# Five small matmul jobs of a one-core hybrid block are issued next to a neighbouring job

## The chip, the cores and the metric

The kernel runs on one core of a Trainium2 chip. The time is the device time of one execution in microseconds (us). Before the change three executions took 463.74, 463.78 and 463.91 us, median 463.78 us. One more execution was profiled: it took 463.29 us, and the span from its first to its last profiled instruction is 461.6 us.

PE is TensorE (PEld its weight loads), DVE is VectorE, ACT is ScalarE, POOL is GpSimd and SP is SyncE.

## The reference, cut to what matters

One transformer block on a sequence of 256 tokens of width 1024: one input projection, three token mixers with four heads of 128 each, a gated merge, an output projection and a feed-forward part.

```python
proj = rms_norm(x, pre_mix_norm) @ w_in
hq, hf, hi, hg, mq, mk, mv, dq, dkv, iq, ik, iw, gates = split(proj)
y_a = hgrn2_mixer(hq, hf, hi, hg, ...)         # gated recurrence, chunks of 64 tokens
y_b = moba_attention(mq, mk, mv, bias_b)       # causal attention
y_c = dsa_attention(dq, c_kv, ..., bias_c, n_keep=64)   # attention to 64 chosen keys
merged = g0 * (y_a @ w_a) + g1 * (y_b @ w_b) + g2 * (y_c @ w_c)
x = x + rms_norm(merged @ w_out)
gate, up = split(rms_norm(x) @ w_ffn_in)
x = x + rms_norm((silu(gate) * up) @ w_ffn_out)
```

The recurrence is computed as a lower triangular matrix of scores for each head: a diagonal part and levels of width 1, 2, 4, ... 64 and, across the two token tiles, 128. That matrix times the values `hi` gives the recurrence's outputs.

## The kernel before, in words

**Weights.** All weights come as one stream of 152 units (u0 to u151), each two tiles of 128 input features by (mostly) 512 columns. SP loads a unit into `raw` (L456), a ring of 10. ACT rounds it into `wh` (L514, "high", a ring of 6), and DVE subtracts to get the rest `wl` (L843, "low"). PE multiplies each unit with both halves of the activations, in 12 matmuls of 512 columns (L1450) or, where the result is wanted by feature, in 24 of 256 (L1444). On DVE `low_until(n)` and on ACT `high_until(n)` do all units up to n at that place of their program; on PE `units(n)` does. Every engine runs its list in the order in which the code is written; semaphores alone tie the lists together.

**Jobs.** Beside the units PE does some 70 small jobs in plain float32 (each such matmul shows as two records in the trace): transposes, attention logits (`dl0`-`dl2` and `ml0`-`ml2`, L1620), attention values (`dO0`, `dO1`, `mO0`, `mO1`, L1632 and L1633), the recurrence's diagonal (`diag`, L1647), its levels (`L1` to `L64`, L1660 and L1664), its last level `L128` (L1700), its outputs (`ho0`, `ho1`, L1715 to L1718). `diag` and the levels use 32 or 64 of the array's columns; logits, values, `L128` and the outputs use all 128 by 128.

**Banks.** Units write PSUM banks 0 to 3, jobs banks 4 to 7 in turn, by their place in the list `JOBS`: job number m gets bank 4 + m mod 4. `begin(name)` on PE waits until the job four places earlier has been read out of that bank. So `dl2` waits for the reading of `diag`, `ml1` of `dO0`, `ml2` of `dO1`, `ho0` of `L128`, `ho1` of `ml0`, and the transposes `mP0` to `mP3` of `ml1`, `ml2`, `ho0` and `ho1`. `JOBS` itself is not changed.

**Who reads them.** DVE: `diagonal()` (L989) reads `diag`, `level(i)` reads the levels, `logits` (L1049) reads the logits, `y_low` (L1078) reads the values after ACT has made `yh` of them (L663), a copy (L1094) reads `L128`. In DVE's list `y_low` of `dO0` and `dO1`, the copy of `L128`, `low_until(44)` (two units), `logits` of `m` and its maxima stand in this order. `ho0` and `ho1` are read by ACT's squares (L719) and at last by DVE (L1124), behind `low_until(48)`. On ACT there stand in order: the sigmoid of the block `hg` (L713, after u41), high of u46, the exponentials (L647), high of u47, the squares (L719), `normalise` (L678), high of u48.

Of the kernel before, what the change touches and what calls it, by code (L numbers as in the profile page):

```python
# [36 lines left out]
P = 128  # L37
# [86 lines left out]
STRIP = 32  # L124
# [48 lines left out]
def build_block(nc, w_stream, x_in, cols_in, eye_in, levels_in, hot_in, rel_in,  # L173
                hg_norm, post_mix, pre_ffn, post_ffn, out):
    ctx = ExitStack()
    with ctx:
# [36 lines left out]
        hqT = sb("hqT", [P, H, S], stack=early)  # L213
        iqT = hqT
        kT = sb("kT", [P, H, S], stack=early)
# [77 lines left out]
        s = {n: sem(n) for n in names}  # L293
# [32 lines left out]
        def after_block(eng, name):  # L326

            eng.wait_ge(*block_read(name, TT - 1))
# [491 lines left out]
        def _(dve):  # L820
# [17 lines left out]
            def low_until(u_end):  # L838

                while next_unit[0] <= min(u_end, len(UNITS) - 1):  # L840
                    u = next_unit[0]
                    dve.wait_ge(high_done, u + 1 - EARLY)
                    did(dve.tensor_tensor(wl[:, u % RING, place(u)], raw[:, u % RING, place(u)],  # L843
                                          wh[:, u % SPLIT, place(u)].bitcast(F32), ALU.subtract), low_done, u + 1 - EARLY)
                    next_unit[0] += 1
# [67 lines left out]
            ps = wait_job(dve, "rel")  # L913
# [11 lines left out]
            ps = wait_job(dve, "ckvT")  # L925
# [29 lines left out]
            ps = wait_job(dve, "ikT")  # L955
# [29 lines left out]
            def diagonal():  # L985

                eye_s = strips[:, N_MASKS:].rearrange("p (o k) -> p o k", o=1).to_broadcast([P, H * TT, STRIP])
                ps = wait_job(dve, "diag")
                did(dve.tensor_tensor(near[:], heads(ps[:, 0:H * S // NSTRIP], H * TT), eye_s, ALU.mult), *job_read("diag"))  # L989

            def level(i):
                w = LEVELS[i]
                ps = wait_job(dve, f"L{w}")
                if w in IN_STRIP:
                    settle()
                    g = STRIP // (2 * w)
                    mask = lvl3[:, i, :].rearrange("p (o g k) -> p o g k", o=1, k=w).to_broadcast([P, H * TT, g, w])
                    upper = near[:].rearrange("p c (g two k) -> p c g two k", two=2, k=w)[:, :, :, 1, :]
                    src = ps[:, 0:H * TT * HALF_STRIP].rearrange("p (c g k) -> p c g k", c=H * TT, k=w)
                    did(dve.copy_predicated(upper, mask, src), *job_read(f"L{w}"))  # L1000
                    return
                if w == STRIP:
                    dve.wait_ge(tri_zeroed, 1)
                for j in range(0, P, 2 * w):
                    src = ps[j:j + w, 0:H * TT * w].rearrange("p (h t k) -> p h t k", h=H, t=TT)
                    ins = dve.tensor_copy(tri4[j:j + w, :, 0:3:2, j + w:j + 2 * w], src)
                    if j + 2 * w < P:
                        did(ins)
                did(ins, *job_read(f"L{w}"))

            dve.wait_ge(s["score_ready"], 2)
            for r in range(NKEEP // 8):
                src = score if r == 0 else work
                for t, (a, z) in enumerate(((0, P), (P, TW))):
                    if r:
                        settle()
                    did(dve.max(top8[:, t], src[:, a:z]))
                    settle()
                    did(dve.match_replace(work[:, a:z], top8[:, t], src[:, a:z], TAKEN))
                if r in (1, 2, 5):  # L1020
                    low_until(22 + r)
                if r == 4:

                    dve.wait_ge(gates_scaled, H)
                    did(dve.tensor_scalar(pre[:], pre[:], TINY, None, ALU.max), s["gates_ready"], 1)
                    low_until(26)
                if r == 6:
                    low_until(27)
                    diagonal()
            low_until(28)  # L1030
            level(0)
            low_until(29)
            settle()
# [59 lines left out]
            ps = wait_job(dve, "L128")  # L1093
# [7 lines left out]
            for t in range(TT):  # L1101
                ps = wait_block(dve, "hg", t)
# [16 lines left out]
            for t in range(TT):  # L1119
                ps = wait_job(dve, f"ho{t}")  # L1120
                for h in range(H):
                    settle()

                    ins = dve.scalar_tensor_tensor(out=stage[:, 1, t, h * P:(h + 1) * P], in0=ps[:, h * P:(h + 1) * P],  # L1124
                                                   scalar=stat(O_RS + H * t + h), in1=gw[:, t, h * P:(h + 1) * P], op0=ALU.mult, op1=ALU.mult)
# [7 lines left out]
            for r in range(NSTRIP):  # L1133
                ps = wait_job(dve, f"yaT{r}")
# [98 lines left out]
            for t in range(TT):  # L1233
                ps = wait_block(dve, "fgu", t)
# [3 lines left out]
            ps = wait_job(dve, "row")  # L1238
# [24 lines left out]
            for j in range(CHUNKS):  # L1263
                low_until(LAST_UNIT[f"fg{j}"] + 3)
                gate(j)
                if j == 0:
                    low_until(LAST_UNIT["fg0"] + 4)
                    ps = wait_job(dve, "fT")
# [9 lines left out]
            for c in range(2):  # L1278
                for t in range(TT):
                    sl = slice(c * 512, (c + 1) * 512)  # L1280
                    ps = wait_block(dve, f"down{c}", t)
# [111 lines left out]
        def _(pe):  # L1393
# [3 lines left out]
            def begin(name):  # L1397

                assert JOBS[next_job[0]] == name, (JOBS[next_job[0]], name)
                next_job[0] += 1  # L1400
                b, n = job_bank(name)
                if n:
                    pe.wait_ge(bank_read[b], n)
                return bank[b]

            def end(name, ins):
                ins.then_inc(bank_full[job_bank(name)[0]], 1)
# [50 lines left out]
            def units(u_end):  # L1458

                while next_unit[0] <= u_end:  # L1460
                    for t in range(TT):
                        products(next_unit[0], t)
                    next_unit[0] += 1
# [89 lines left out]
            ps = begin("rel")  # L1553
# [14 lines left out]
            for i in range(2):  # L1568
                ps = begin(f"kc{i}")
                for k in range(2):  # L1570
                    h = 2 * i + k
                    for r in range(RT):
                        for w_, c_ in ((wh, ckvh), (wl, ckvh), (wh, ckvl)):
                            at = SHIFT + r * HW + h * P
                            ins = pe.matmul(ps[:, k * S:(k + 1) * S], w_[:, u % (SPLIT if w_ is wh else RING), at:at + P], c_[:, r, :],  # L1575
                                            start=r == 0 and w_ is wh and c_ is ckvh, stop=r == RT - 1 and c_ is ckvl)
# [3 lines left out]
            for t in range(TT):  # L1580
                ps = begin(f"vc{t}")
                for r in range(RT):
                    for c_, w_ in ((ckvh, wh), (ckvh, wl), (ckvl, wh)):
                        ins = pe.matmul(ps[:], c_[:, r, t * P:(t + 1) * P], w_[:, u % (SPLIT if w_ is wh else RING), r * HW:(r + 1) * HW],  # L1584
                                        start=r == 0 and w_ is wh and c_ is ckvh, stop=r == RT - 1 and c_ is ckvl)
# [8 lines left out]
            for i in range(0, 6, 2):  # L1594
# [3 lines left out]
                t, n = INDEXER[i][0], len(INDEXER[i][1])  # L1598
                w = 512 // n
                for k in range(n):  # L1600
                    for ps, (_, its_heads) in zip(pair, INDEXER[i:i + 2]):
                        h = its_heads[k]
                        b = DI * (h % 2)
                        ins = pe.matmul(ps[:, k * w:(k + 1) * w], iqT[b:b + DI, h // 2, t * P:(t + 1) * P], ikT[b:b + DI, 0:w], start=True, stop=True)  # L1604
# [33 lines left out]

            tokens_of = [(h * TT + t, h, t) for h in range(H) for t in range(TT)]

            after_block(pe, "hq")
            pe.wait_ge(s["gates_ready"], 1)
            ps = begin("diag")
            for c, h, t in tokens_of:
                for j in range(0, P, STRIP):
                    at = slice(t * P + j, t * P + j + STRIP)
                    ins = pe.matmul(ps[j:j + STRIP, c * STRIP:(c + 1) * STRIP], kT[:, h, at], hqT[:, h, at], start=True, stop=True)  # L1647
            end("diag", ins)

            def level(i):  # L1650

                pe.wait_ge(s["level_built"], i + 1)
                w = LEVELS[i]
                ps = begin(f"L{w}")
                for c, h, t in tokens_of:
                    if w in IN_STRIP:
                        for j in range(0, P, STRIP):
                            at = slice(t * P + j, t * P + j + STRIP)
                            upper = qp[:, h, at].rearrange("p (g two k) -> p g two k", two=2, k=w)[:, :, 1, :]
                            ins = pe.matmul(ps[j:j + STRIP, c * HALF_STRIP:(c + 1) * HALF_STRIP], kT[:, h, at], upper, start=True, stop=True)  # L1660
                    else:
                        for j in range(0, P, 2 * w):
                            a = t * P + j
                            ins = pe.matmul(ps[j:j + w, c * w:(c + 1) * w], kT[:, h, a:a + w], qp[:, h, a + w:a + 2 * w], start=True, stop=True)  # L1664
                end(f"L{w}", ins)

            units(26)
            level(0)
            units(27)
            after_block(pe, "dq")  # L1670
            after_job(pe, "kc1")
            logits("d")
# [15 lines left out]
            prob_transposes("d")  # L1688
            units(38)
            level(6)  # L1690
            units(39)
            after_job(pe, "dP3")
            after_job(pe, "vc1")
            values("d", vc)
            units(40)

            pe.wait_ge(s["level_built"], len(LEVELS) + 1)
            ps = begin("L128")
            for h in range(H):
                ins = pe.matmul(ps[:, h * P:(h + 1) * P], kT[:, h, 0:P], qp[:, h, P:S], start=True, stop=True)  # L1700
            end("L128", ins)
            units(41)
            after_block(pe, "mq")
            after_job(pe, "mkT3")
            logits("m")
            units(43)
            after_job(pe, "L128")
            pe.wait_ge(tri_near, NSTRIP)
            after_block(pe, "hi")
# [148 lines left out]
```

## Time and profile before

| what | value |
|---|---|
| median of three executions | 463.78 us (463.74 to 463.91) |
| profiled execution, its own time | 463.29 us |
| its span | 461.6 us |
| PE busy | 454.1 us, 98% of the span |
| DVE busy | 301.5 us, 65% |
| ACT busy | 248.9 us, 54% |
| POOL busy | 49.1 us, 11% |

Busy time on PE counts from the start of a matmul to its modelled end, and matmuls overlap; start-to-start distances tell more. In the chain of waits each piece starts where the one before ends, so its pieces add up without overlap; in the timeline each row has its own start. The two clocks of one event can differ by up to 0.3 us, so a difference is always taken within one view.

### The profile page before, as it was taken

How to read it: one execution, taken by the hardware profiler on the slowest of the kernel's cores; microseconds unless marked ns; L12 is line 12 of the kernel's file. 1: busy time of each engine (PE TensorE's matmuls, PEld its weight loads, DVE VectorE, ACT ScalarE, POOL GpSimd, SP SyncE). 2: the span in 40 equal slices, each digit the busy share in tenths (PEclk: the TensorE clock that was granted, in tenths of full speed). 3: DMA queues.
4: the chain of work that ended last, by engine and by line, in shares of the span. 5: the costliest groups of instructions: out<-in, count | busy, mean ns of one | idle time of the engine just before them, and what ended most of it. 6: DMA issues, size and time to landing. Idle time of an engine off the chain costs nothing.

```text
span 461.6 us, 8038 instructions
## 1 busy us (share of the span) xinstructions
PE 454.1 (98%) x3318; PEld 400.3 (87%) x3318; DVE 301.5 (65%) x403; ACT 248.9 (54%) x370; POOL 49.1 (11%) x50
## 2 busy tenths in 40 slices
PE   8999999999999999999999999999999999999994
PEld 7799798987788888888888888999999999888883
DVE  4657689898628746577449797866565665743532
ACT  5768369338485955526443462855544554433410
POOL 2301002456630100000000000100000000000000
PEclk9999999999999999999999999999999999999999
DMA  8997665545434464569565544666666656766202
GB/s 296 398 296 221 187 172 179 173 130 159 148 125 135 140 183 136 184 186 322 190 210 186 184 168 148 216 192 189 188 191 207 192 187 188 247 200 186 89 0 91
DMA packets 26024, 85.60 MB, mean 185 GB/s; under 512 B 3171, under 2 KB 4740, under 8 KB 25988
## 3 DMA queue, kind: packets, MB, share of 16 engines
q1 hardware_dynamic: 25268, 84.31, 57.4%
q10 hardware_dynamic: 720, 0.79, 0.5%
q8 instruction: 26, 0.43, 0.4%
q14 instruction: 10, 0.08, 0.1%
HBM read 83.84 MB, written 1.25 MB: 184 GB/s over the span
## 4 chain that ended last, share of the span: by engine, by line
PE 97%; DVE 1%; DMA 1%; SPq 0%; ACT 0%; issue 0%; DVEq 0%
PE bank L1450 56%; PE bank L1444 31%; PE bank L1476 1%; PE bank L1620 1%; PE bank L1485 1%; DMA raw<-w_stream 1%; PE bank L1632 1%; PE bank L1660 1%; PE bank L1604 1%; PE bank L1584 1%; PE bank L1575 1%; PE bank L1521 1%; PE bank L1523 0%; PE bank L1526 0%; PE bank L1633 0%; PE bank L1664 0%
## 5 line engine op out<-in xcount | busy, mean ns | idle before, releaser
L843 DVE TENSOR_TENSOR wl<-raw,wh 128x1024 fp32r<-128x1024 f32 (+1 forms) x150 | 185.0, 1267 | 44.3 <-ACT wh L514 44.0
L514 ACT ACTIVATE wh<-raw 128x1024 fp32r<-128x1024 f32 (+1 forms) x150 | 153.5, 1049 | 83.7 <-PE bank L1450 42.0
L1444 PE MATMUL bank<-hTh,wh 128*128 128x256 f32 x416 | 116.2, 279 | 0.0
L1444 PE MATMUL bank<-hTl,wh 128*128 128x256 f32 x416 | 115.1, 277 | 0.0
L1444 PE MATMUL bank<-hTh,wl 128*128 128x256 f32 x416 | 115.1, 277 | 0.0
L1450 PE MATMUL bank<-wh,hTh 128*128 128x512 f32 (+1 forms) x216 | 85.4, 395 | 0.2 <-DVE wl L843 0.2
L1450 PE MATMUL bank<-wh,hTl 128*128 128x512 f32 (+1 forms) x216 | 83.0, 384 | 0.0
L1450 PE MATMUL bank<-wl,hTh 128*128 128x512 f32 (+1 forms) x216 | 83.0, 384 | 0.0
L1444 PEld LDWEIGHTS bank<-hTh,wh 128*128 128x128 f32 x416 | 78.1, 188 | 0.5 <-issue 0.3
L1444 PEld LDWEIGHTS bank<-hTh,wl 128*128 128x128 f32 x416 | 78.2, 188 | 0.1
L1444 PEld LDWEIGHTS bank<-hTl,wh 128*128 128x128 f32 x416 | 78.2, 188 | 0.0
L1450 PEld LDWEIGHTS bank<-wh,hTh 128*128 128x128 f32 x216 | 40.5, 188 | 9.0 <-issue 1.4
L1450 PEld LDWEIGHTS bank<-wh,hTl 128*128 128x128 f32 x216 | 40.6, 188 | 8.1
L1450 PEld LDWEIGHTS bank<-wl,hTh 128*128 128x128 f32 x216 | 40.6, 188 | 7.2
L1450 PE MATMUL bank<-wh,fTh 128*128 128x512 f32 x88 | 34.2, 389 | 0.0
L1450 PE MATMUL bank<-wl,fTh 128*128 128x512 f32 x88 | 34.2, 389 | 0.0
L1450 PE MATMUL bank<-wh,fTl 128*128 128x512 f32 x88 | 34.2, 389 | 0.0
L1379 POOL TENSOR_TENSOR st<-st 128x1 f32<-128x1 f32 x4 | 2.2, 554 | 284.1 <-DVE st L1286 166.6
L1254 DVE TENSOR_TENSOR fa<-bank,fg 128x512 f32<-128x512 f32 x10 | 6.9, 692 | 23.4 <-PE bank L1444 23.4
L1450 PEld LDWEIGHTS bank<-wl,fTh 128*128 128x128 f32 x88 | 16.5, 188 | 3.4
L1450 PEld LDWEIGHTS bank<-wh,fTl 128*128 128x128 f32 x88 | 16.5, 188 | 3.4
L1450 PEld LDWEIGHTS bank<-wh,fTh 128*128 128x128 f32 x88 | 16.5, 188 | 3.4
(227 smaller groups left out, 528.7 us busy)
## 6 DMA issues: line engine op xcount, KB each, us to landing
raw<-w_stream SPq DMA_DIRECT2D x146, 512.0 KB, 4.1
raw<-w_stream SPq DMA_DIRECT2D x4, 328.0 KB, 6.5
x<-x_in SPq DMA_DIRECT2D x4, 256.0 KB, 4.2
raw<-w_stream SPq DMA_DIRECT2D x4, 256.0 KB, 4.3
bias<-bias_scratch SPq DMA_DIRECT2D x8, 128.0 KB, 4.8
x<-x_in SPq DMA_DIRECT2D x1, 1024.0 KB, 5.7
out<-mo SPq DMA_DIRECT2D x3, 256.0 KB, 2.0
post<-post_mix ACTq DMA_DIRECT2D x1, 512.0 KB, 9.8
```

Source lines behind the costliest of these rows:

```text
L514: did(act.activation(wh[:, u % SPLIT, place(u)], raw[:, u % RING, place(u)], ACT.Copy), high_done, u + 1 - EARLY)
L843: did(dve.tensor_tensor(wl[:, u % RING, place(u)], raw[:, u % RING, place(u)], wh[:, u % SPLIT, place(u)].bitcast(F32), ALU.subtract), low ...
L1254: did(dve.tensor_tensor(fa[:, j % 2, t], ps[:], fg[:, j % 2, t], ALU.mult), *block_read(f"fu{j}", t))
L1444: ins = pe.matmul(bank[bk][:, i * S:(i + 1) * S], w_[:, k, h * P:(h + 1) * P], x_[:, kt, :], start=first, stop=final, skip_group_check=True)
L1450: ins = pe.matmul(bank[bk][:, 0:w], lhs[:, kt, t * P:(t + 1) * P], rhs[:, k], start=first, stop=final)
L1476: ins = pe.transpose(ps[:, i * P:(i + 1) * P], src, eye[:])
L1485: ins = pe.transpose(ps[:, m * STRIP:(m + 1) * STRIP], src[rows], eye[rows, rows])
L1521: pe.matmul(banks[t], hTh[:, k, at], high, start=k == 0, stop=False)
L1575: ins = pe.matmul(ps[:, k * S:(k + 1) * S], w_[:, u % (SPLIT if w_ is wh else RING), at:at + P], c_[:, r, :], start=r == 0 and w_ is wh an ...
L1584: ins = pe.matmul(ps[:], c_[:, r, t * P:(t + 1) * P], w_[:, u % (SPLIT if w_ is wh else RING), r * HW:(r + 1) * HW], start=r == 0 and w_ i ...
L1604: ins = pe.matmul(ps[:, k * w:(k + 1) * w], iqT[b:b + DI, h // 2, t * P:(t + 1) * P], ikT[b:b + DI, 0:w], start=True, stop=True)
L1620: ins = pe.matmul(ps[:, k * w:(k + 1) * w], qT[:, h, t * P:(t + 1) * P], kcT[:, h, 0:w], start=True, stop=True)
```

## The change: what it does

On PE the job `diag` moves from behind u24 to directly ahead of `L1`, behind u26, and u27 moves from between `L1` and the logits `d` to behind them. Further on, the values `d` (`dO0`, `dO1`) move behind u40, and u41, u42 and u43 move from between `L128`, the logits `m` and the outputs to behind the outputs. On DVE `diagonal()` moves from behind the seventh round of the top-key search to behind the low half of u28. ACT's, POOL's and SP's lists stay.

```diff
@@ vector engine
                 if r == 6:
                     low_until(27)
-                    diagonal()
             low_until(28)
+            diagonal()
             level(0)
@@ tensor engine
-            after_block(pe, "hq")
-            pe.wait_ge(s["gates_ready"], 1)
-            ps = begin("diag")
...
-            end("diag", ins)
 
             units(26)
+            after_block(pe, "hq")
+            pe.wait_ge(s["gates_ready"], 1)
+            ps = begin("diag")
...
+            end("diag", ins)
             level(0)
-            units(27)
             after_block(pe, "dq")
             after_job(pe, "kc1")
             logits("d")
...
             level(6)
-            units(39)
+            units(40)
             after_job(pe, "dP3")
             after_job(pe, "vc1")
             values("d", vc)
-            units(40)
 
             pe.wait_ge(s["level_built"], len(LEVELS) + 1)
...
-            units(41)
             after_block(pe, "mq")
             after_job(pe, "mkT3")
             logits("m")
-            units(43)
             after_job(pe, "L128")
```

The first place on PE, before. L1647 is `diag`, L1660 here is `L1`, L1620 the logits `d`; the L1450 behind `diag` is u25, the L1444 behind `L1` is u27.

```order
L1647 MATMUL bank<-hqT,kT 32x32 [waits bank_read5,gates_ready,bank_read1]
L1647 MATMUL bank<-hqT,kT 32x32 x31
L1450 MATMUL bank<-wh,hTh 128x512 [waits low_done]
...
L1444 MATMUL bank<-hTl,wh 128x256
L1660 MATMUL bank<-qp,kT 32x16 [waits bank_read6,level_built]
L1660 MATMUL bank<-qp,kT 32x16 x31
L1444 MATMUL bank<-hTh,wh 128x256 [waits low_done]
...
L1620 MATMUL bank<-kcT,qT 128x128 [waits bank_read7,bank_read5,bank_read1]
L1620 MATMUL bank<-kcT,qT 128x128 x3
```

The same place now; `diag` has become L1666 and `L1` L1652.

```order
L1444 MATMUL bank<-hTl,wh 128x256
L1666 MATMUL bank<-hqT,kT 32x32 [waits bank_read5,gates_ready,bank_read1]
L1666 MATMUL bank<-hqT,kT 32x32 x31
L1652 MATMUL bank<-qp,kT 32x16 [waits bank_read6,level_built]
L1652 MATMUL bank<-qp,kT 32x16 x31
L1620 MATMUL bank<-kcT,qT 128x128 [waits bank_read7,bank_read5,bank_read1]
L1620 MATMUL bank<-kcT,qT 128x128 x3
L1620 MATMUL bank<-kcT,qT 128x256 [waits bank_read4]
L1620 MATMUL bank<-kcT,qT 128x256
L1620 MATMUL bank<-kcT,qT 128x256 [waits bank_read5]
L1620 MATMUL bank<-kcT,qT 128x256
L1444 MATMUL bank<-hTh,wh 128x256 [waits low_done]
```

`diag`, `L1` and the logits now stand in one row, and the last logits matmuls (`bank_read5`, the bank of `diag`) waits for the reading of a job of the same row.

The second place on PE, before: the end of the values `d` (L1633), `L128` (L1700), the logits `m` (L1620) and the outputs (L1715, L1717), with u40, u41, u42 and u43 between them.

```order
L1633 MATMUL bank<-probT,vc 128x128
L1450 MATMUL bank<-wh,hTh 128x512 [waits low_done]
...
L1700 MATMUL bank<-qp,kT 128x128 [waits bank_read6,level_built]
L1700 MATMUL bank<-qp,kT 128x128 x3
L1450 MATMUL bank<-wh,hTh 128x512 [waits low_done]
...
L1620 MATMUL bank<-kcT,qT 128x128 [waits bank_read7,bank_read5,bank_read1]
...
L1450 MATMUL bank<-wh,hTh 128x512 [waits bank_read0,low_done]
...
L1715 MATMUL bank<-x,tri 128x128 [waits bank_read3,bank_read6,tri_near]
L1715 MATMUL bank<-x,tri 128x128 x3
L1717 MATMUL bank<-x,tri 128x128 [waits bank_read7]
```

The same place now; `L128` has become L1698 and the outputs L1711 and L1713.

```order
L1633 MATMUL bank<-probT,vc 128x128
L1698 MATMUL bank<-qp,kT 128x128 [waits bank_read6,level_built]
L1698 MATMUL bank<-qp,kT 128x128 x3
L1620 MATMUL bank<-kcT,qT 128x128 [waits bank_read7,bank_read5,bank_read1]
L1620 MATMUL bank<-kcT,qT 128x128 x3
L1620 MATMUL bank<-kcT,qT 128x256 [waits bank_read4]
L1620 MATMUL bank<-kcT,qT 128x256
L1620 MATMUL bank<-kcT,qT 128x256 [waits bank_read5]
L1620 MATMUL bank<-kcT,qT 128x256
L1711 MATMUL bank<-x,tri 128x128 [waits bank_read3,bank_read6,tri_near]
L1711 MATMUL bank<-x,tri 128x128 x3
L1713 MATMUL bank<-x,tri 128x128 [waits bank_read7]
```

The four jobs stand in one row with no unit between them, and the waits for banks 4, 5, 6 and 7 are for jobs of this row.

On DVE `diagonal()` (L989) moves behind the last two rounds of the search and behind the low half of u28 (L843).

```order
 L1019 MATCH_REPLACE work<-top,work 128x256
+L1017 MAX top<-work 128x8
+L1019 MATCH_REPLACE work<-top,work 128x128
+L1017 MAX top<-work 128x8
+L1019 MATCH_REPLACE work<-top,work 128x256
+L843 TENSOR_TENSOR wl<-raw,wh 128x1024
 L989 TENSOR_TENSOR near<-bank,strips 128x256
```

Nothing else moves on DVE: the reading of the values, of `L128` and of the logits `m`, with two low halves between them, stays as it was.

## Rows read from the trace of the kernel before

**Rows 1.** PE's waits: line waited for, total us, times, longest.
```profile
PE bank L1450 <- DVE wl L843: 0.2, 1, 0.2
```
**Rows 2.** The chain of waits, first place: start us, us, what.
```profile
79.56 0.69 PE bank L1647 x51
80.25 2.94 PE bank L1450 x12
...
86.68 2.94 PE bank L1444 x24
89.62 2.62 PE bank L1620 x16
92.24 2.83 PE bank L1444 x24
...
206.76 51.90 PE bank L1450 x228
...
291.87 5.65 PE bank L1444 x48
```
**Rows 3.** PE's timeline around `diag`: start us, us, engine, line, operation.
```profile
79.17 0.39 PE L1450 MATMUL bank<-wh,hTl 128*128 128x512 f32 x1
79.49 0.76 PE L1647 MATMUL bank<-hqT,kT 128*32 128x32 f32 x64
```
**Rows 4.** DVE's timeline, first place: the low half of u28.
```profile
84.44 1.22 DVE L843 TENSOR_TENSOR wl<-raw,wh 128x1024 fp32r<-128x1024 f32 x1
```
**Rows 5.** The chain of waits, second place.
```profile
132.73 0.43 PE bank L1632 x2
...
135.35 2.75 PE bank L1450 x12
138.10 0.89 PE bank L1700 x8
...
141.75 2.62 PE bank L1620 x16
...
149.87 0.89 PE bank L1715 x8
```
**Rows 6.** PE's timeline, second place: values `d`, u41, u44, `mP`.
```profile
132.57 0.60 PE L1632 MATMUL bank<-probT,vc 128*128 128x256 f32 x2
...
138.75 0.48 PE L1450 MATMUL bank<-wh,hTh 128*128 128x512 f32 x1
...
152.30 0.47 PE L1450 MATMUL bank<-wh,hTh 128*128 128x512 f32 x1
...
163.40 0.94 PE L1485 MATMUL bank<-eye,prob 32*128 32x32 f32 x48
```
**Rows 7.** DVE's timeline, second place; in brackets the idle time before.
```profile
136.09 0.69 DVE L1078 TENSOR_TENSOR yl<-bank,yh 128x512 fp32r<-128x512 f32 x1 [0.62 <-ACT yh L663]
139.04 0.69 DVE L1094 COPY tri<-bank 128x512 f32<-128x512 f32 x1 [2.25 <-PE bank L1700]
139.64 2.35 DVE L843 TENSOR_TENSOR wl<-raw,wh 128x1024 fp32r<-128x1024 f32 x2
142.68 2.48 DVE L1049 SCALAR_TENSOR_TENSOR prob<-bank,st,bias 128x512 f32<-128x512 f32 x3 [0.69 <-PE bank L1620]
...
158.38 3.13 DVE L1124 SCALAR_TENSOR_TENSOR stage<-bank,st,x 128x128 f32<-128x128 f32 x8
```
**Rows 8.** ACT's timeline, second place.
```profile
141.79 0.69 ACT L713 ACTIVATE x<-bank,st 128x512 f32<-128x512 f32 x1 [0.68 <-PE bank L1450]
...
147.04 0.40 ACT L647 ACTIVATE prob<-prob,st 128x128 f32<-128x128 f32 x1 [2.32 <-DVE st L1054]
...
152.58 0.69 ACT L719 ACTIVATE tmp<-bank,st 128x512 f32<-128x512 f32 x1 [0.39 <-PE bank L1718]
...
155.94 2.00 ACT L514 ACTIVATE wh<-raw 128x1024 fp32r<-128x1024 f32 x2
```
**Rows 9.** Stretch after the last matmul: us, PE, PEld, DVE, ACT, POOL busy, granted clock, DMA.
```profile
457.00:459.00 2.00, 0.00 (x0) 0.00 (x0) 1.90 (x4) 0.00 (x0) 0.53 (x1) 1.00 0.00 0
```

More of the change, by code:

```diff
@@ L1639, in _ @@
             tokens_of = [(h * TT + t, h, t) for h in range(H) for t in range(TT)]
-            after_block(pe, "hq")
-            pe.wait_ge(s["gates_ready"], 1)
-            ps = begin("diag")
[L1644 to L1647, printed above, removed]
-            end("diag", ins)
             def level(i):
@@ L1667, in _ @@
             units(26)
+            after_block(pe, "hq")
+            pe.wait_ge(s["gates_ready"], 1)
+            ps = begin("diag")
+            for c, h, t in tokens_of:
+                for j in range(0, P, STRIP):
+                    at = slice(t * P + j, t * P + j + STRIP)
+                    ins = pe.matmul(ps[j:j + STRIP, c * STRIP:(c + 1) * STRIP], kT[:, h, at], hqT[:, h, at], start=True, stop=True)
+            end("diag", ins)
             level(0)
-            units(27)
             after_block(pe, "dq")
```

## The prediction, made before the changed kernel had run

> **What bounds the kernel now.** I read PE's waits first. There are three, all in the first 17 us, and the last and smallest is the 0.2 us of [rows 1]; after that PE waits for nobody. So every microsecond that PE works is a microsecond of the end time, and every new wait of PE is a loss that nothing gives back. The chain of waits says the same: from one piece to the next it stays on PE all through the two stretches of the change [rows 2, 5]. A change that only reorders PE's list can therefore win in one way, by cheaper joints between pieces of PE work, and lose in one way, by making PE arrive at a wait too early. I priced the joints in the chain and in PE's timeline, and then followed DVE and ACT through their own timelines to see whether they are ready when PE now comes [rows 4, 7, 8].
>
> **First place, the joints of the diagonal.** A unit of 12 matmuls takes 51.90/228 x 12 = 2.73 us where nothing is in between [rows 2]. Behind `diag` it takes 2.94 us: leaving a job that uses 32 columns costs 0.21 us, beside the job's own 0.69 us [rows 2]. Entering one costs 0.32 - 0.23 = 0.09 us: 0.32 us between the last matmul of u24 and the first of `diag`, where matmuls of 512 columns otherwise follow at 0.23 us [rows 3, 2]; this is within the 0.69 us. With `diag` directly ahead of `L1`, a job of the same shape, one entry and one exit go: -0.09 - 0.21 = -0.30 us.
>
> Against that stands what becomes of u27 and the logits. Before, `L1` was left into u27 (2.94 us), then came the logits (2.62) and u28 (2.83), together 8.39 us [rows 2]. Now `L1` is left into the logits. The trace shows no exit from 32 columns into a full-width float32 job. Its bounds are 0 and 0.21 us; I take 0.21, because the nearest row, the exit into u25, has that, and what is left is the same. Behind the logits u27 and u28 follow as 48 matmuls of 256 columns. The trace has such 48 behind a full-width float32 job, and they took 5.65 us [rows 2]. So 2.62 + 0.21 + 5.65 = 8.48 us, 0.09 us more than before. First place together: -0.30 + 0.09 = about -0.2 us; with a free exit -0.4.
>
> The Trainium skill, page "TensorEngine Tiling (Array Packing)", section "Key Properties", says that a change of the tiling mode drains the engine, and a change of tile alone does not. By that rule the exit into the logits is a full one, and the sum stays at the 0.21 us taken; were it free the sum would be 0.2 us lower.
>
> Does PE meet a wait here? `dl2` takes the bank of `diag`, so it needs DVE's `diagonal()`. `diag` now starts at 79.56 + 2.73 + 2.83 = 85.1 and ends at 85.7 us (u26 keeps a price like that of u28). On DVE the low half of u28, at 84.44 for 1.22 us before [rows 4], comes some 0.4 us earlier, without `diagonal()` ahead of it, so DVE is free at 85.3 and has read the bank by about 86.3. PE comes to `dl2` after `diag`, `L1` (0.7), the exit and two thirds of the logits (1.75): 88.3 us. Two microseconds to spare; I price this edit's waits at nothing. If that cover were gone PE would stand for at most the same DVE step, 1.2 us. The other users of the moved parts have more room: POOL's first level needs `L1`, which comes 0.2 us earlier.
>
> **Second place, the joints.** Values, `L128`, logits and outputs all use the full array. A unit behind one of them takes 2.75 us [rows 5] instead of 2.73, and entering costs under 0.01 us. Three such joints go: about -0.1 us, bounds 0 and -0.15.
>
> **Second place, the waits.** Let V be the first matmul of the values. Without waits PE goes through them in 135.35 - 132.73 = 2.62 us, `L128` 0.89, the logits 2.62, `ho0` 0.89 [rows 5], and comes to `ho1` at V + 7.02. Its bank is that of `ml0`, which DVE has to read first. DVE's list is unchanged: `y_low` of `dO1`, copy of `L128`, two low halves, then `ml0`. `y_low` of `dO1` started at 136.09 - 132.57 = V + 3.52 [rows 6, 7], held by ACT's copy and so by PE; this stays. Before, DVE idled 2.25 us for `L128` and 0.69 us for the logits [rows 7]. Both idle times go, because PE is now ahead: copy of `L128` at V + 3.52 + 0.60 (0.60 is the step from 139.04 to 139.64), low halves at V + 4.72, done 2.35 us later at V + 7.07, the first third of the 2.48 us of logits done at V + 7.90 [rows 7]. DVE starts an instruction about 0.1 us before the last one's recorded end, which takes 0.1 off; waking PE puts about 0.1 on. First new wait: 7.90 - 7.02 = 0.88, I take 0.85 us, range 0.7 to 1.1. Behind the waiting `ho1` PE holds `ho1` and then u41; nobody else's lateness is helped by it. The banks before it are in time: `dO0` is read long before `ml1`, `dO1` at V + 4.2 before `ml2` at V + 5.3, `L128` at V + 4.8 before `ho0` at V + 6.1.
>
> Let T be the first matmul of u41, now behind the outputs. The next job, `mP`, needs the bank of `ho1`, and DVE reads that (L1124) at the end of a long chain which starts when the block `hg`, finished by u41, is there. Before, u41 stood ahead of the logits and the outputs; now it stands behind them, and the chain has only u42 to u47 to hide behind. ACT takes the second tile of `hg` at 141.79 - 138.75 = T + 3.04 [rows 6, 8]. From there to the high half of u48 it took 155.94 - 141.79 = 14.15 us, of which it idled 2.32 us for DVE's maxima and 0.39 us for `ho1` [rows 8]; both go, because the outputs are done before u41 begins, and DVE's logits end by V + 9.6, with the two steps of the maxima after them, while ACT is through with `hg` only at T + 3.7, which is V + 13 (T is V + 7.02 + 0.85 and two more thirds of the outputs, 1.78). So 11.44 us stay. The high half of u48 to DVE's L1124 took 158.38 - 155.94 = 2.44 us, L1124 itself 3.13 us [rows 7, 8]. Sum: T + 3.04 + 11.44 + 2.44 + 3.13 = T + 20.05. PE from T to `mP`: u44 to u47 took 163.40 - 152.30 = 11.10 us behind the outputs [rows 6], and three more units 3 x 2.73 = 8.19: T + 19.29. Second new wait: 0.76 us, with the waking 0.85, range 0.6 to 1.1. Behind it on PE stand `mP`, u48, u49 and the values `m`; the low half of u49 comes right behind L1124 and has some two microseconds to spare, and ACT's reading of `mP` follows `mP` as before.
>
> The Trainium skill, same page, section "PSUM Bottleneck", says that a faster run of TensorE does not make the reading of PSUM faster, which may then become the limit. Here no run gets faster, yet jobs without units between them arrive faster, and by that rule each would wait for its reader. By the rows three of the four reused banks are free in time, and the sum holds only the one at `ho1`.
>
> **Sum.** -0.30 + 0.09 - 0.10 + 0.85 + 0.85 = +1.4 us. On the profiled execution: span 461.6 to 463.0, own time 463.29 to 464.7 us. The median of the runs lies 0.49 us above that execution, so I forecast 463.78 + 1.4 = 465.2 us. With the bounds of the joints (-0.57 to -0.2) and of the waits (1.3 to 2.2) the likeliest case runs from 464.5 to 465.8 us.
>
> **Rivals.**
> (a) Not slower: the readers are in time and only the joints count. It would need the bank of `ml0` free before V + 7.02 and that of `ho1` before T + 19.29; from those points on each microsecond of lateness counts in full. Both free gives 463.78 - 0.3 = 463.5 us. For it: each miss is under 0.9 us at the end of a chain of 7.9 and 20 us, so errors of a tenth in the chain would remove it. Against: the chains are sums of recorded rows with their idle time taken out, and order is fixed.
> (b) Only one of the two waits comes: 463.78 - 0.3 + 0.85 = 464.3 us. For the second wait speaks the least, since its chain is the longest.
> (c) PE's clock falls while it waits. After a fall a matmul would last twice as long until the clock returns; the level granted in the profile is 1.00, the 2.4 GHz. [...] Against: in the 2 us after the kernel's end in which PE does nothing the granted clock is still 1.00 [rows 9], and the waits here are half as long.
> (d) A third wait, at `dl2` (price up to 1.2 us) or at a unit whose low half is late: about 466.3 us. Against: the two microseconds worked out above.
> (e) The joints are worth much more than shown. To be faster by 0.93 us the four joints would have to give three times their rows and both waits be absent.
>
> **How the numbers follow.** 0.2% of 463.78 is 0.93 us, so faster is under 462.85 and slower is over 464.71; that is what a measurement of this kernel can tell from no change. Chances: the forecast 0.60, of which some 0.06 falls under 464.71; (a) 0.08; (b) 0.17; (c) 0.03; (d) 0.10; (e) 0.02. Faster 0.02, same 0.06 + 0.08 + 0.17 = 0.31, slower 0.67. The range from 464.2 to 466.0 us holds the forecast, most of (b) and a part of (d), and leaves out about 0.18.
>
> **What would show it.** In the profile after: PE's waits have two new rows, `ho1` (L1713) for DVE L1049 and `mP` (L1485) for DVE L1124, of 0.7 to 1.1 us each. In the chain u25 takes 2.73 instead of 2.94 us, the two units behind the logits `d` 5.65 together. On ACT the idle times ahead of L647 and of the second L719 are gone, and DVE runs L1094, L843 and L1049 without a gap. The prediction is wrong if PE waits for nothing (then the time is about 463.5), if the wait at `mP` is missing (ACT's chain was shorter than its rows), or if a wait appears at `dl2`.

## The result and the profile after

The changed kernel takes 464.73 us, median of 22 runs, and the kernel before 463.71 us, median of 22 beside them: 1.02 us more. The ratio on record is 1.0025 (that of the two medians is 1.0022), with a 95% interval of 1.0017 to 1.0033, that is 0.8 to 1.5 us. So the changed kernel is slower. Whether by more than the 0.2% that the prediction set as the bound is not shown: the median lies 0.02 us over its 464.71 us, and the interval reaches under 0.2%.

PE's waits show where the time went. The columns are the line, what it waited for, us in total, times, longest.

```profile
PE bank L1509 <- DVE qp L850: 1.2, 1, 1.2
PE bank L1521 <- DVE wh L873: 0.9, 1, 0.9
PE bank L1485 <- DVE stage L1124: 0.8, 1, 0.8
PE bank L1713 <- DVE prob L1049: 0.6, 1, 0.6
PE bank L1450 <- DVE wl L843: 0.2, 1, 0.2
```

Three of the rows are of the kernel's first 18 us. They stood there before as well, with 1.2, 0.3 (L1521) and 0.2 us [rows 1]. Two are new: `ho1` (L1713) waits for DVE's reading of the logits, and the transposes `mP` (L1485) for DVE's reading of the outputs.

The profiled execution took 465.29 us, with a span of 463.6, 2.0 us longer than the span before. Not all of this is the change's: the first matmul of u2 starts 0.78 us later, at a wait for the first weights. The stretch that the change touches is better taken by itself, from the first matmul of u22 to that of u48. PE's timeline has, before (columns: start us, us, engine, line, operation):

```profile
71.21 0.40 PE L1450 MATMUL bank<-wh,hTh 128*128 128x512 f32 x1
...
98.51 0.40 PE L1450 MATMUL bank<-wh,hTh 128*128 128x512 f32 x1
...
164.27 0.50 PE L1450 MATMUL bank<-wh,hTh 128*128 128x512 f32 x1
```

and after:

```profile
72.05 0.39 PE L1450 MATMUL bank<-wh,hTh 128*128 128x512 f32 x1
...
98.92 0.40 PE L1450 MATMUL bank<-wh,hTh 128*128 128x512 f32 x1
...
166.24 0.50 PE L1450 MATMUL bank<-wh,hTh 128*128 128x512 f32 x1
```

That is 93.06 and 94.19 us: +1.13. The rows in the middle are the first matmul of u30, behind the first place: -0.43 us up to there, +1.56 us behind it. From u48 to the end it is 297.3 us in both. This stretch is the measure for the experiments as well, since it is free of what the first weights do in one execution.

**First place.** The chain of waits after, to be read against [rows 2] and against `L1` before:

```profile
86.02 0.67 PE bank L1660 x51
```

The same place after:

```profile
83.11 2.83 PE bank L1444 x24
85.94 0.69 PE bank L1666 x50
86.63 0.57 PE bank L1652 x50
87.21 2.82 PE bank L1620 x16
90.02 5.46 PE bank L1444 x48
```

`L1` directly behind `diag` takes 0.57 us where it took 0.67, the 2.94 us unit behind `diag` is gone, the logits take 2.82 us in place of 2.62, and u27 and u28 together 5.46 us. From u22 to u30 PE needs 98.92 - 72.05 = 26.87 us in place of 98.51 - 71.21 = 27.30: -0.43.

**Second place.** PE's timeline; in brackets the idle time before a row and what ended it:

```profile
141.82 1.05 PE L1711 MATMUL bank<-x,tri 128*128 128x128 f32 x8
143.47 0.49 PE L1713 MATMUL bank<-x,tri 128*128 128x128 f32 x2 [0.60 <-DVE prob L1049]
...
145.28 0.47 PE L1450 MATMUL bank<-wh,hTh 128*128 128x512 f32 x1
...
164.22 0.39 PE L1450 MATMUL bank<-wh,hTl 128*128 128x512 f32 x1
165.37 0.94 PE L1485 MATMUL bank<-eye,prob 32*128 32x32 f32 x48 [0.76 <-DVE stage L1124]
```

`ho1` starts 143.47 - 141.82 = 1.65 us behind `ho0`, where 0.89 is its length [rows 5]: 0.76 us. The matmul behind it follows 0.1 us late as well, so the wait costs 0.87. `mP` starts 165.37 - 164.22 = 1.15 us behind the last matmul of u47, where 0.32 is usual ahead of a job of this kind: 0.83 us. The bracket says less than a wait costs, since the matmul ahead of it counts as busy to its modelled end: 143.47 - (141.82 + 1.05) = 0.60 us.

DVE's timeline shows both readers late, as in [rows 7]:

```profile
139.20 0.69 DVE L1078 TENSOR_TENSOR yl<-bank,yh 128x512 fp32r<-128x512 f32 x1 [0.62 <-ACT yh L663]
139.81 0.68 DVE L1094 COPY tri<-bank 128x512 f32<-128x512 f32 x1
140.41 2.35 DVE L843 TENSOR_TENSOR wl<-raw,wh 128x1024 fp32r<-128x1024 f32 x2
142.67 2.06 DVE L1049 SCALAR_TENSOR_TENSOR prob<-bank,st,bias 128x512 f32<-128x512 f32 x3
...
162.10 3.13 DVE L1124 SCALAR_TENSOR_TENSOR stage<-bank,st,x 128x128 f32<-128x128 f32 x8
```

The idle times of 2.25 and 0.69 us ahead of the copy and the logits are gone; DVE works without a gap and is still behind PE, with two low halves (L843, 2.35 us) ahead of the logits. ACT has no gap either, where [rows 8] had 2.32 and 0.39 us:

```profile
148.33 0.69 ACT L713 ACTIVATE x<-bank,st 128x512 f32<-128x512 f32 x1 [0.69 <-PE bank L1450]
...
151.28 0.40 ACT L647 ACTIVATE prob<-prob,st 128x128 f32<-128x128 f32 x1
...
155.76 1.23 ACT L719 ACTIVATE tmp<-bank,st 128x512 f32<-128x512 f32 x2
...
159.67 1.99 ACT L514 ACTIVATE wh<-raw 128x1024 fp32r<-128x1024 f32 x2
```

From the second tile of `hg` to the high half of u48 it takes 159.67 - 148.33 = 11.34 us. The chain that ended last therefore leaves PE. By engine it had, before and now:

```profile
PE 97%; DVE 1%; DMA 1%; SPq 0%; ACT 0%; issue 0%; DVEq 0%
PE 92%; DVE 3%; ACT 3%; DMA 1%; issue 1%; SPq 0%; DVEq 0%; ACTq 0%
```

### The profile page after: what moved, and what is told of

Read it like the earlier page. It is cut to its first block, busy times and chain, and to the rows that moved or that the text cites. A ratio compares the mean times of both kernels' runs of the same rounds, so it can differ in the third digit from the quotient of the medians.

```text
span 463.6 us, 8038 instructions
## 1 busy us (share of the span) xinstructions
PE 454.0 (98%) x3318; PEld 400.0 (86%) x3318; DVE 301.4 (65%) x403; ACT 248.9 (54%) x370; POOL 49.1 (11%) x50
## 4 chain that ended last, share of the span: by engine, by line
PE 92%; DVE 3%; ACT 3%; DMA 1%; issue 1%; SPq 0%; DVEq 0%; ACTq 0%
PE bank L1450 52%; PE bank L1444 31%; PE bank L1476 1%; DMA raw<-w_stream 1%; DVE wl L843 1%; PE bank L1485 1%; ACT prob L647 1%; PE bank L1632 1%; PE bank L1652 1%; PE bank L1604 1%; DVE stage L1124 1%; PE bank L1620 1%; PE bank L1584 1%; PE bank L1575 1%; ACT wh L514 1%
## 5 line engine op out<-in xcount | busy, mean ns | idle before, releaser
L843 DVE TENSOR_TENSOR wl<-raw,wh 128x1024 fp32r<-128x1024 f32 (+1 forms) x150 | 185.0, 1267 | 43.6 <-ACT wh L514 43.3
L1444 PE MATMUL bank<-hTh,wh 128*128 128x256 f32 x416 | 116.1, 279 | 0.0
L1444 PE MATMUL bank<-hTl,wh 128*128 128x256 f32 x416 | 115.1, 277 | 0.0
L1444 PE MATMUL bank<-hTh,wl 128*128 128x256 f32 x416 | 115.1, 277 | 0.0
L1450 PE MATMUL bank<-wh,hTh 128*128 128x512 f32 (+1 forms) x216 | 84.9, 393 | 0.2 <-DVE wl L843 0.2
L1450 PE MATMUL bank<-wh,hTl 128*128 128x512 f32 (+1 forms) x216 | 83.0, 384 | 0.0
L1450 PE MATMUL bank<-wl,hTh 128*128 128x512 f32 (+1 forms) x216 | 82.9, 384 | 0.0
L1444 PEld LDWEIGHTS bank<-hTh,wh 128*128 128x128 f32 x416 | 78.1, 188 | 0.5 <-issue 0.3
L1444 PEld LDWEIGHTS bank<-hTh,wl 128*128 128x128 f32 x416 | 78.2, 188 | 0.1
L1444 PEld LDWEIGHTS bank<-hTl,wh 128*128 128x128 f32 x416 | 78.2, 188 | 0.0
L1450 PEld LDWEIGHTS bank<-wh,hTh 128*128 128x128 f32 x216 | 40.6, 188 | 9.1 <-issue 1.4
L1450 PEld LDWEIGHTS bank<-wh,hTl 128*128 128x128 f32 x216 | 40.5, 188 | 8.1
L1450 PEld LDWEIGHTS bank<-wl,hTh 128*128 128x128 f32 x216 | 40.6, 188 | 7.2
L1450 PE MATMUL bank<-wl,fTh 128*128 128x512 f32 x88 | 34.2, 389 | 0.0
L1450 PE MATMUL bank<-wh,fTh 128*128 128x512 f32 x88 | 34.2, 389 | 0.0
L1450 PE MATMUL bank<-wh,fTl 128*128 128x512 f32 x88 | 34.2, 389 | 0.0
L1450 PEld LDWEIGHTS bank<-wh,fTl 128*128 128x128 f32 x88 | 16.5, 188 | 3.5
L1450 PEld LDWEIGHTS bank<-wl,fTh 128*128 128x128 f32 x88 | 16.5, 188 | 3.4
L1450 PEld LDWEIGHTS bank<-wh,fTh 128*128 128x128 f32 x88 | 16.5, 188 | 3.3
```

What stands on the lines that cost most here:

```text
L1444: ins = pe.matmul(bank[bk][:, i * S:(i + 1) * S], w_[:, k, h * P:(h + 1) * P], x_[:, kt, :], start=first, stop=final, skip_group_check=True)
L1450: ins = pe.matmul(bank[bk][:, 0:w], lhs[:, kt, t * P:(t + 1) * P], rhs[:, k], start=first, stop=final)
```

## The experiments

Each was timed in five rounds beside the kernel before. "Stretch" is the time from u22 to u48 in its profile, 93.06 us before and 94.19 after the change.

| run | median us | before beside it | ratio, 95% interval | stretch us | against before |
|---|---|---|---|---|---|
| first place only | 463.24 | 463.74 | 1.0001 (0.9981 to 1.0021) | 92.63 | -0.43 |
| second place only | 465.17 | 463.74 | 1.0035 (1.0023 to 1.0047) | 94.72 | +1.66 |
| logits read first | 463.82 | 463.74 | 1.0006 (0.9996 to 1.0015) | 93.35 | +0.29 |
| outputs read first | 463.98 | 463.74 | 1.0011 (1.0000 to 1.0023) | 93.37 | +0.31 |
| both read first | 463.05 | 463.54 | 0.9994 (0.9981 to 1.0007) | 92.71 | -0.35 |
| u41 ahead | 464.01 | 463.54 | 1.0012 (0.9999 to 1.0026) | 93.54 | +0.48 |
| `diag` only | 463.46 | 463.54 | 0.9996 (0.9976 to 1.0015) | 92.75 | -0.31 |
| u27 only | 463.74 | 463.54 | 1.0005 (0.9991 to 1.0019) | 92.96 | -0.10 |

The intervals are wider than most of these differences. The verdicts below rest on the stretch and on rows. The medians' differences lie within 0.3 us of those of the stretch and have the same sign in all runs but u27 only (+0.20 against -0.10), and alone they tell only the second place from before.

The stretch has a part that wavers and a part that repeats. From u22 to u30 the kernel before needs 27.30 us and the run with the second place only, whose list is the same there, 27.41. From u30 to u48 the kernel before and the three runs that have the second place as before all need 65.76 us; the changed kernel needs 67.32 and the second place only 67.31; logits read first and u41 ahead 66.47, outputs read first 66.50, both read first 65.64. So 0.1 us in the table is no finding by itself, while the two waits stand far outside of that.

**First place only.** The changed kernel with the second place put back:

```diff
             level(6)
-            units(40)
+            units(39)
...
             values("d", vc)
+            units(40)
...
             end("L128", ins)
+            units(41)
...
             logits("m")
+            units(43)
```

> Only the first place of the change (diag beside L1, u27 behind the logits d); the second place as in the kernel before. Theory (joints alone count here, no new wait): 0.43 us less than the kernel before, as the profile after has it between the first matmul of u22 and that of L2; time about 463.3 us, ratio 0.9991, and no new row in PE's waits. Rival (the moved diag delays DVE's search and its low halves, which is paid further on): no gain or a loss, ratio 1.000 or more, with a later unit waiting for its low half.

The stretch is 0.43 us shorter, to the hundredth what the profile after has, and PE's waits have no new row. The moved `diagonal()` delays nothing that PE waits for, and the rival falls.

**Second place only.** The changed kernel with `diag` and u27 put back, on PE and on DVE:

```diff
+            after_block(pe, "hq")
...
+            end("diag", ins)
...
             units(26)
-            after_block(pe, "hq")
...
-            end("diag", ins)
             level(0)
+            units(27)
```

> Only the second place (values, L128, logits m and outputs in one row, u41 to u43 behind them). Theory (two new waits of PE, 0.87 and 0.83 us, less 0.12 us of joints): 1.58 us more than the kernel before, time about 465.3 us, ratio 1.0034, both waits in the profile. Rival (the waits come from PE being early through the first place): smaller waits here, by the 0.43 us that the first place saves, so ratio 1.002 or less.

The stretch is 1.66 us longer, 1.55 of them behind u30, the median 1.43. PE's waits have both new rows in full:

```profile
PE bank L1485 <- DVE stage L1124: 0.8, 1, 0.8
PE bank L1714 <- DVE prob L1049: 0.6, 1, 0.6
```

The second place makes both waits by itself; that PE is 0.4 us earlier through the first place has no part in it.

**Logits read first.** One line moved on DVE of the changed kernel:

```diff
-            low_until(44)
             logits("m", 1, 0)
+            low_until(44)
             maxima(1)
```

> The changed kernel, and on DVE the reading of the logits m stands ahead of the low halves of u43 and u44. Theory (each wait has its own cause: the first is the two low halves ahead of the reading of ml0, the second starts at the block hg, which comes after the outputs in any case): the wait at ho1 goes, the wait at mP stays at 0.8 us, time 0.87 us less than the changed kernel, about 463.85 us, ratio to the kernel before 1.0004. Rival (the second wait is the first one handed on, through outputs that are late for ACT's squares): both go, 1.7 us less, about 463.0 us, ratio 0.9986. Second rival (the time saved at ho1 is lost at mP): no gain.

The wait at `ho1` is gone, the one at `mP` is whole. In PE's waits there remains of the two:

```profile
PE bank L1485 <- DVE stage L1124: 0.8, 1, 0.8
```

The stretch falls by 94.19 - 93.35 = 0.84 us, the median lies 0.08 us over the kernel before where it was 1.02. So each wait has its own cause: outputs that are ready 0.87 us earlier leave the second as long as it was, because its deadline and its chain both start at u41 and move together. The theory is right, both rivals fall.

**Outputs read first.** Also one move on DVE (`low_until(52)` further down does u48 then):

```diff
-            low_until(48)
             dve.wait_ge(s["o_rstd"], 1)
...
             low_until(52)
```

> The changed kernel, and on DVE the last reading of the outputs (L1124) stands ahead of the low half of u48. Theory (DVE stood behind the low half of u48, which waits for ACT's high half at the end of ACT's chain; without it L1124 waits only for POOL's root, some 1.7 us earlier): the wait at mP goes, the wait at ho1 stays at 0.87 us, u48 still has its low half in time, time 0.83 us less than the changed kernel, about 463.9 us, ratio to the kernel before 1.0004. Rival (the reading is late because the outputs or their squares are late): L1124 starts at the same distance behind u41 as now and the wait at mP stays. Second rival (the low half of u48 comes late instead): the wait moves to u48 with about the same length.

Now the wait at `mP` is gone and the one at `ho1` is whole:

```profile
PE bank L1712 <- DVE prob L1049: 0.6, 1, 0.6
```

DVE's reading now waits for POOL's root instead of standing behind u48:

```profile
161.62 3.12 DVE L1123 SCALAR_TENSOR_TENSOR stage<-bank,st,x 128x128 f32<-128x128 f32 x8 [2.04 <-POOL st L1336]
```

It starts 161.62 - 146.56 = 15.06 us behind u41, where it was 162.10 - 145.28 = 16.82: 1.76 us earlier. The stretch falls by 0.82 us. The low half of u48 is done in time; no unit waits.

**Both read first.** Both moves together:

> The changed kernel with both moves on DVE: the logits m are read ahead of the low halves of u43 and u44, and the outputs are read ahead of the low half of u48. Theory (two separate waits, each cured by its own move): no wait of PE in this stretch, only the joints are left, 0.43 + 0.12 us less than the kernel before; time about 463.15 us, ratio 0.9988. Rival (the two cures get in each other's way, a low half of u43 or u48 is late): one wait of up to 0.8 us is left, about 463.9 us.

No wait of PE is left in the stretch, and the stretch is 92.71 us: -0.35 against the kernel before, where -0.55 was expected. The missing 0.2 us is in the first place, in the pace of u27 and u28 (below), not in a wait. Its median lies 0.49 us under the kernel before beside it, but the interval (0.9981 to 1.0007) does not tell it from no change. The run with the first place only has the same drop (0.50 us, by the stretch 0.43) and is not told from no change either, so no version here is shown to be faster than the kernel before. What is shown is that the two waits were the whole loss and that both can be removed; what the joints are worth is under the bound of 0.2%.

**u41 ahead.** The cause of the second wait from the other side: its chain gets more time.

```diff
             level(6)
-            units(40)
+            units(41)
             after_job(pe, "dP3")
```

> The changed kernel with u41, the last unit of the block hg, ahead of the values d and not behind the outputs. Theory (the chain that makes mP wait starts at hg, so it starts some 12 us earlier against mP): the wait at mP goes, the wait at ho1 stays at 0.87 us, about 463.9 us. Rival (the chain starts at the outputs or their squares): the wait at mP stays or grows, since u41 no longer stands between the outputs and mP: from 464.7 to 466 us.

The wait at `mP` is gone, though only u42 to u47 stand between the outputs and `mP` now; the one at `ho1` stays (0.6 us in PE's waits). So the second chain does begin at `hg`. The stretch is 0.48 us longer than before and not 0.3, as the terms would have it (-0.43 - 0.12 + 0.87); again 0.2 us are in u27 and u28.

**`diag` only** and **u27 only**, the two halves of the first place (second place as before):

> Only diag is moved beside L1; u27 stays between L1 and the logits d, and the second place is as before. Theory (one entry into and one exit from a job of 32 columns go): 0.30 us less between the first matmul of u22 and that of u48 than the 93.06 us of the kernel before, time about 463.4 us. Rival (the whole gain of the first place comes from u27 and u28 running as one row of 48): no change here.

> Only u27 is moved behind the logits d; diag stays behind u24, and the second place is as before. Theory (the exit from 32 columns is only moved, the unit behind the logits has the same price as before): between +0.09 us, as predicted, and -0.13 us, as the row of 48 in the profile after went (5.74 us from its first matmul to the next job, where u27 and u28 took 2.85 and 3.11 apart); time 463.6 to 463.8 us. Rival (this is where the first place gains): 0.4 us less, 463.3 us.

`diag` beside `L1` gives -0.31 us, with u27, the logits and u28 at 2.94, 2.62 and 2.83 us in the chain as in [rows 2]; the prediction had -0.30. Moving u27 gives -0.10, not the +0.09 of the prediction: the logits, u27 and u28 take 2.82 + 5.46 = 8.28 us in place of 8.39. The chain of the second run:

```profile
86.71 2.82 PE bank L1620 x16
89.53 5.46 PE bank L1444 x48
```

and of the run with u41 ahead, where the same instructions stand behind `L1`:

```profile
86.99 2.82 PE bank L1620 x16
89.81 5.65 PE bank L1444 x48
```

The logits cost 0.20 us more in both, as taken. The 48 matmuls take 5.46 us in one and 5.65 in the other.

## Why the prediction was right, step by step

The forecast was +1.4 us, 465.2; measured are +1.02 us in the median (0.8 to 1.5 by the interval) and +1.13 us in the stretch. Direction, mechanism and range held. That the median came out on the far side of 464.71 us, by 0.02, is luck; that the kernel is slower is not.

- **PE waits for nobody, so a wait is a loss in full.** Right. Removing the wait at `ho1` gives 0.84 us of stretch, the one at `mP` 0.82, out of 0.87 and 0.83 us that they cost in the rows.
- **First wait, 0.85 us.** Measured 0.87. The chain was said to free the bank at V + 7.90 less 0.1. The profile has V at 135.68, and the first logits end some 0.7 us behind 142.67 (PE starts at 143.47, V + 7.79). Of the four banks that are used again inside the row only this one made PE wait, as the rows had it.
- **Second wait, 0.85 us.** Measured 0.83. From u41 to the end of the reading the prediction had 20.05 us; after, it is 162.10 + 3.13 - 145.28 = 19.95. What moving one reader and moving u41 do shows that both ends of the chain were read rightly.
- **Joints of the second place, -0.10.** From u30 to u48 the stretch is 0.12 us shorter with both readers moved than before (65.64 against 65.76). The profile after has 67.32 there: 65.64 + 0.87 + 0.83 = 67.34.
- **Joint of `diag` and `L1`, -0.30.** Measured -0.31 by itself.
- **u27 behind the logits, +0.09.** This is the term that was mis-sized. The exit from 32 columns into the logits was rightly put at 0.21 (0.20 measured). What the Trainium skill says of it, page "TensorEngine Tiling (Array Packing)", section "Key Properties", that a change of the mode drains the engine, agrees with the 2.82 us against 2.62; the rows show this price, not what the engine does in it. But the 5.65 us for 48 matmuls was taken from one row of before, and this run of matmuls takes 5.46 us in the profile after and, to 0.01, in four others, 5.65 in two. So the term is -0.10 or +0.09, by the pace that the run takes. The chain of before had the faster pace as well:

```profile
27.18 5.45 PE bank L1444 x48
```

- **`diag`'s reading is in time.** Right; `dl2` waits in no profile.
- **Rivals.** (a) and (b), readers in time, did not come; they come when a reader is moved, and give 463.05 and 463.8 to 464.0 us where the prediction had 463.5 and 464.3 for them. (c) the clock did not fall: the granted clock is 1.00, the level of 2.4 GHz, in the stretches of both waits. No run has a fall between two pieces of PE's work, so what one would cost is not shown here. The rows of the two stretches (columns: us, PE, PEld, DVE, ACT and POOL busy, granted clock, DMA share, GB/s):

```profile
140.00:150.00 10.00, 9.40 (x56) 8.18 (x55) 9.29 (x12) 3.67 (x6) 0.00 (x0) 1.00 0.07 11
150.00:170.00 20.00, 19.24 (x129) 15.74 (x128) 13.54 (x20) 19.62 (x41) 1.83 (x2) 1.00 0.57 180
```

(d) no third wait. (e) the joints of all places together, with the pace of u27 and u28 in them, are worth 0.35 to 0.55 us, not three times the 0.31 that the rows said.

The sum with measured terms: -0.31 - 0.10 - 0.12 + 0.87 + 0.83 = +1.17 us, against +1.13 in the stretch. Its 0.2 us under the forecast are the pace of u27 and u28.

## What to carry to other kernels

Where the busy engine waits for nobody, moving its small jobs together can only win what the joints cost, and that is read from the row behind a job: 0.3 us for a pair of jobs with 32 columns, 0.04 us for full-width ones. What it can lose is read from the jobs' readers: for each buffer that is used again inside the group, follow the reader's own list with its idle time taken out, and compare it with the time at which the busy engine now comes. If the reader is late, look for work ahead of it that nobody waits for yet; here two low halves and one low half stood there, and moving them behind the reading gave the loss back.

## What the runs showed of the hardware that was not expected

Matmuls of 256 columns in one unbroken run follow each other at one of two paces, 113 or 118 ns, in the runs of 24 and 48 read here. In the profile after, u27 and u28 settle at 113 ns a few matmuls after the logits (5.46 us for 48). With u41 ahead or both readers moved, the same run stays at 118 ns to its end (5.65 us). The list of PE up to there is the same in those kernels, and the granted clock is 1.00 in all.

Nor does it take the change to alter the pace. The unit u21 stands ahead of everything that was moved; it takes 2.74 us in four of the ten traces and 2.83 in six. Before and after:

```profile
68.64 2.74 PE bank L1444 x24
```

```profile
69.38 2.83 PE bank L1444 x24
```

The paces of the two places do not go together: after, u21 is the slow one and u27 and u28 are fast; with u41 ahead it is the other way round. Other runs keep theirs in all ten traces, such as the 48 matmuls of 5.45 us above and the 5.65 us of [rows 2]. There is one trace of each kernel, and what sets the pace was not tried, so it stays open. It moves the time by 0.1 us for 24 matmuls, which is as much as a joint is worth.
